# A ring of ten weight chunks, and x added to the output product by VectorE

**Profiler page.** How to read it: one execution, slowest core, us unless ns; L and a number is a source line. 1 busy time by engine, 2 the same in 40 slices (tenths; PEclk the granted TensorE clock), 3 DMA queues, 4 the chain that set the end, 5 groups by cost and what they waited for, 6 DMA issues and landing times.

```text
span 1190.8 us, 13530 instructions
## 1 busy us (share of the span) xinstructions
PE 1123.2 (94%) x5463; PEld 494.4 (42%) x5463; DVE 258.7 (22%) x537; ACT 177.1 (15%) x386; POOL 24.3 (2%) x47
## 2 busy tenths in 40 slices
PE   7999999989999999999999999999999999999996
PEld 6988778633333333333333333333333333333331
DVE  1435665332111112211111111111111111111112
ACT  2422331021111111111111111111111111111112
POOL 0430000000000000000000000000000000000000
PEclk9999999999999999999999999999999999999999
DMA  9653524757999999999999999999999999999994
GB/s 315 239 168 147 212 71 142 281 230 292 430 430 431 432 432 431 432 432 432 432 432 432 432 432 431 431 432 431 432 432 432 432 431 432 432 431 431 431 428 208
DMA packets 51762, 440.85 MB, mean 370 GB/s; under 512 B 9862, under 2 KB 11192, under 8 KB 27160
## 3 DMA queue, kind: packets, MB, share of 16 engines
q1 hardware_dynamic: 50836, 438.94, 88.3%
q0 software_dynamic: 528, 0.92, 0.3%
q10 hardware_dynamic: 372, 0.62, 0.2%
HBM read 439.02 MB, written 1.05 MB: 370 GB/s over the span
## 4 chain that ended last, share of the span: by engine, by line
PE 60%; DMA 32%; DVE 5%; ACT 1%; issue 1%; DVEq 0%; SPq 0%; ACTq 0%
PE ps L860 35%; DMA ring<-in_w_gate_up 31%; PE ps L537 9%; PE ps L777 2%; PE ps L793 2%; DVE a_sb L1414 2%; PE ps L881 2%; DVE g_sb L1410 1%; DVE g_sb L1406 1%; PE ps L583 1%; PE ps L912 1%; ACT s_sb L1108 1%; PE ps L874 1%; PE ps L709 1%; PE ps L600 1%
## 5 line engine op out<-in xcount | busy, mean ns | idle before, releaser
L860 PE MATMUL ps<-ring,xe 128*64 128x512 f32 x2048 | 453.7, 594 | 34.6 <-DMA ring<-in_w_gate_up 34.6
L860 PEld LDWEIGHTS ps<-ring,xe 128*64 128x64 f32 x2048 | 143.9, 137 | 326.3 <-issue 245.4
L860 PE MATMUL ps<-ring,aT 128*64 128x512 f32 x1024 | 226.8, 595 | 0.0
L1406 DVE TENSOR_SCALAR g_sb<-ps 128x512 f32<-128x512 f32 x32 | 22.1, 692 | 760.7 <-PE ps L860 760.7
L860 PEld LDWEIGHTS ps<-ring,aT 128*64 128x64 f32 x1024 | 70.7, 137 | 133.9 <-issue 133.1
L537 PE MATMUL ps<-bufB,raw 128*128 128x256 f32 x512 | 112.8, 379 | 0.0
L537 PEld LDWEIGHTS ps<-bufB,raw 128*128 128x128 f32 x512 | 96.3, 190 | 12.6
L1108 ACT ACTIVATE s_sb<-g_sb 128x512 f32<-128x512 f32 x32 | 20.1, 629 | 505.7 <-DVE g_sb L1406 505.7
L881 PE MATMUL ps<-y_sb,scat 64*128 64x512 f32 x264 | 74.2, 640 | 0.7 <-ACT y_sb L1118 0.7
L860 PE MATMUL ps<-bufB,onehot 128*64 128x512 f32 x256 | 61.8, 604 | 1.0 <-DVE onehot L1387 1.0
L1118 ACT ACTIVATE y_sb<-ps 128x512 f32<-128x512 f32 x32 | 19.1, 597 | 206.8 <-PE ps L860 206.8
(11 more groups left out here) (225 smaller groups left out, 598.7 us busy)
## 6 DMA issues: line engine op xcount, KB each, us to landing
ring<-in_w_gate_up SPq DMA_DIRECT2D x128, 2048.0 KB, 30.5
ring<-in_w_down SPq DMA_DIRECT2D x64, 2048.0 KB, 35.0
raw<-in_w_in SPq DMA_DIRECT2D x18, 1024.0 KB, 7.2
raw<-in_w_out SPq DMA_DIRECT2D x4, 1024.0 KB, 4.9
raw<-in_w_mem_kv SPq DMA_DIRECT2D x2, 1024.0 KB, 6.5
raw<-in_w_up_nsa SPq DMA_DIRECT2D x4, 512.0 KB, 6.3
raw<-in_w_in SPq DMA_DIRECT2D x2, 560.0 KB, 12.2
x_sb<-in_x SPq DMA_DIRECT2D x2, 512.0 KB, 4.2
```

Of the source, the lines that this page charges most:

```text
L860: m = pe.matmul(ps[SLOTS * h:SLOTS * (h + 1), bank, :], lhs, rhs[:, 512 * h:512 * (h + 1)], start=start, stop=True, skip_group_check=True)
L1406: dve.tensor_scalar(g_sb[:, :], ps[:, GATE_BANK, :], LIMIT, None, ALU.min).then_inc(e_g, 1)
```

**Old kernel.**

| what | value |
| --- | --- |
| median of 3 runs (lowest, highest) | 1194.0 us (1193.66, 1197.03) |
| time of the profiled execution | 1193.1 us |
| its span | 1190.8 us |
| PE, weight loads, DVE, ACT busy | 94%, 42%, 22%, 15% |
| chain that ended last | PE 60%, DMA 32%, DVE 5%, ACT 1% |
| mean granted clock of PE | 0.997 |
| DMA rate in most slices of the expert stage | 430 to 432 GB/s |
| one expert in the chain, 285.40 to 528.08 us | 26.97 us (9 experts) |
| load of a ring chunk, issue to landing, median | 30.5 us (gate and up), 35.0 us (down) |

**Reference program.**

```python
x = x + merged @ w_out[l]                       # merged: gated sum of three mixers
x = x + moe_ffn(rms_norm(x, norm_ffn[l]), ...)
return rms_norm(x, norm_final)

def moe_ffn(h, ...):
    logits = h @ w_router + b_router
    top_val, top_idx = lax.top_k(logits, 4)
    weights = softmax(top_val)
    for e in range(32):
        y = clamped_swiglu(h @ w_gate_up[e] + b_gate_up[e]) @ w_down[e] + b_down[e]
        out = out + combine[:, e:e + 1] * y     # combine: the weights, 0 where not chosen
```

**Change tried.** The ring has ten slots. Slots 8 and 9 lie outside the ring's tile: slot 8 over buffers of the attention, slot 9 over `onsa`, `opool`, `omem` and `x_sb`. Chunk 8 is asked for after chunk 4, chunk 9 when x has been read for the last time. PE's `add_x` in front of the product is gone: VectorE adds x to the product in place in `x_sb`, then scales; PE later copies the sum back into the banks (`keep_sum`) in four places among the router's steps. ScalarE squares the sum from `x_sb`. The loop is unrolled by ten, with two experts behind it; columns of `pos` and `wgt` are laid out with a pitch of 40. The temporaries of the experts lie over `bufA`, `gffn`, `eq4` and the new `accT`. The load of norm_final goes from ScalarE's queue before the experts to SyncE's queue behind the last weight chunk.

```diff
-NCOL = ROUNDS * NE
+NCOL = (ROUNDS - 1) * 40 + NE
-RING = 8
-SHARED = SLOTS_OF_CHUNK * RING - RAW
-UNROLL = 4
+RING = 10
+LOW = 8
+SHARED = SLOTS_OF_CHUNK * LOW - RAW
+UNROLL = 10
+LEFT = NE % UNROLL
+PITCH = 40
...
+        chunks = [ring[:, i] for i in range(LOW)]
+        chunks += [sb("chunk8", [P, 4, D], at=top[0])[:, :, :], sb("chunk9", [P, 4, D], at=late_at)[:, :, :]]
...
@@ SyncE
             sp.wait_ge(s_mrg, 4)
-            for i in range(3, SHARED // 2):
-                load_chunk(sp, 0, i, i)
-            for j in range(SHARED // 2, RING):
+            load_first(sp, 3)
+            load_first(sp, 4)
+            load_first(sp, 8)
+            for j in range(SHARED // 2, LOW):
                 for i in range(2):
                     computed(sp, last_use(*CHUNKS[len(CHUNKS) - RAW + 2 * j - SHARED + i]))
-                load_chunk(sp, j // EXPERT_CHUNKS, j % EXPERT_CHUNKS, j)
+                load_first(sp, j)
+            sp.wait_ge(s_xadd, 1)
+            load_first(sp, 9)
...
-            for j in range(UNROLL * EXPERT_CHUNKS - RING):
-                load_next(more_rounds * NE + (NE - UNROLL), j)
+            for j in range(LEFT * EXPERT_CHUNKS - RING):
+                load_next(more_rounds * (PITCH // UNROLL) + NE // UNROLL, j)
+            sp.wait_ge(e_mul, more_rounds * (PITCH * EXPERT_CHUNKS) + (NE * EXPERT_CHUNKS - 4))
+            sp.dma_start(gfin[:, :], ins["norm_final"].partition_broadcast(P)).then_inc(s_gf, 16)
...
@@ TensorE
-            def add_x(b):
-
-                o = start(pe, f"acc{b}")
-                pe.matmul(o[:, :], ident, x_sb[:, b // 2, 512 * (b % 2):512 * (b % 2) + 512], start=True, stop=False,
-                          skip_group_check=True)
+            def keep_sum(b):
+
+                pe.wait_ge(s_hx, b + 1)
+                m = pe.matmul(ps[:, JOBS[f"acc{b}"][0], :], ident, x_sb[:, b // 2, 512 * (b % 2):512 * (b % 2) + 512],
+                              start=True, stop=True, skip_group_check=True)
+                if b == 3:
+                    m.then_inc(s_xadd, 1)
...
-            for b in range(4):
-                add_x(b)
             product(0, range(KD))
...
             product(3, range(6, KD))
+            keep_sum(0)
             turn_sum(1, 1)
             part_logits(1, 0)
             part_logits(1, 1)
             logits(1)
+            keep_sum(1)
+            keep_sum(2)
...
             m.then_inc(full_of("cnt"), 1)
+            keep_sum(3)
...
@@ ScalarE
-                    act.wait_ge(s_h2, 2 * t + half + 1)
+                    act.wait_ge(s_hx, 2 * t + half + 1)
...
-            act.wait_ge(s_bparts, 16 * 12)
-            act.dma_start(gfin[:, :], ins["norm_final"].partition_broadcast(P)).then_inc(s_gf, 16)
...
@@ VectorE
-                dve.tensor_tensor(h2[:, t, at], o, gffn[:, at], ALU.mult).then_inc(s_h2, 1)
+                dve.tensor_tensor(x_sb[:, t, at], o, x_sb[:, t, at], ALU.add).then_inc(s_hx, 1)
+                dve.wait_ge(s_hx, 2 * t + half + 1)
+                dve.tensor_tensor(h2[:, t, at], x_sb[:, t, at], gffn[:, at], ALU.mult).then_inc(s_h2, 1)
...
@@ every engine's loop over the experts
-            with pe.Fori(0, more_rounds * (NE // UNROLL) + (NE // UNROLL - 1)) as i:
+            with pe.Fori(0, more_rounds * (PITCH // UNROLL) + NE // UNROLL) as i:
                 for q in range(UNROLL):
-                    expert(i * UNROLL + q, q, False)
+                    expert(i, q, False)
```

More of the change, by code:

```diff
@@ L119 @@
 EXPERT_CHUNKS = 6
-RING = 8
-SHARED = SLOTS_OF_CHUNK * RING - RAW
-UNROLL = 4
+RING = 10
[4 more added lines that the diff above has]
+PITCH = 40
 GATE_BANK, UP_BANK, TOKEN_BANK, Y_BANK = 4, 5, 6, 7
-assert len(CHUNKS) % RAW == 0 and UNROLL * EXPERT_CHUNKS % RING == 0 and NE % UNROLL == 0
+assert len(CHUNKS) % RAW == 0 and UNROLL * EXPERT_CHUNKS % RING == 0 and PITCH % UNROLL == 0 and LEFT
 def job_order():
@@ L240, in build @@
         stat = sb("stat", [P, 40])
-        gfin_at = top[0]
-        gfin = sb("gfin", [P, D])
-        bpart, = stacked(gfin_at, 4 * D, ("bpart", [P, 3, 512], BF16))
+        turn_at = top[0]
+        accT = sb("accT", [P, 2, 4, P])
         def const(name):
@@ L253, in build @@
         ring_at = top[0]
-        ring = sb("ring", [P, RING, 4, D])
+        ring = sb("ring", [P, LOW, 4, D])
+        gfin = sb("gfin", [P, D], at=ring_at + 2 * 7 * slot_bytes)
         raw = sb("raw", [P, RAW, 4, 512], at=ring_at + SHARED * slot_bytes)
@@ L275, in build @@
         omem = sb("omem", [P, 2, T])
-        pbuf_at = top[0]
+        x_sb = sb("x_sb", [P, NT, D])
+        chunks = [ring[:, i] for i in range(LOW)]
+        chunks += [sb("chunk8", [P, 4, D], at=top[0])[:, :, :], sb("chunk9", [P, 4, D], at=late_at)[:, :, :]]
         pbuf = sb("pbuf", [P, 3, 2, 512])
@@ L279, in build @@
         pcT = sb("pcT", [P, 2, T])
-        x_sb = sb("x_sb", [P, NT, D])
-        late_end = top[0]
         bufA_at = top[0]
@@ L285, in build @@
         vcol = sb("vcol", [P, 96])
-        ones, diag, rbs = stacked(gfin_at, 4 * D, ("ones", [P, P]), ("diag", [P, NT, P]), ("rbs", [P, T]))
+        ones, diag, rbs = stacked(turn_at, 4 * D, ("ones", [P, P]), ("diag", [P, NT, P]), ("rbs", [P, T]))
         w2 = sb("w2", [P, HD])
@@ L302, in build @@
         selb = sb("selb", [P, NT, NE], BF16)
+        eq_at = top[0]
         eq4 = sb("eq4", [P, NT, TOPK, NE])
@@ L307, in build @@
         cstage, = stacked(gffn_at, 4 * D, ("cstage", [P, NCONST - NF]))
-        accT, lgp, xjunk = stacked(pbuf_at, 4 * 3 * 2 * 512, ("accT", [P, NT, KD, P]), ("lgp", [P, NT, P]),
-                            ("xjunk", [P, 512]))
+        bpart, = stacked(gffn_at, 4 * D, ("bpart", [P, 3, 512], BF16))
+        lgp = sb("lgp", [P, NT, P])
+        xjunk = sb("xjunk", [P, 512], BF16)
+        xe, xg, aT, g_sb = stacked(
+            bufA_at, 8 * D, ("xe", [P, 4, 2, SLOTS]), ("xg", [P, 512]), ("aT", [P, 4, 2, SLOTS]), ("g_sb", [P, 512]))
+        s_sb, u_sb = stacked(gffn_at, 4 * D, ("s_sb", [P, 512]), ("u_sb", [P, 512]))
+        a_sb, = stacked(gffn_at, 2 * D, ("a_sb", [P, 512]))
+        y_sb, scat = stacked(turn_at, 4 * D, ("y_sb", [P, 512]), ("scat", [P, 2, T]))
+        gw, = stacked(eq_at, 2 * D, ("gw", [P, 2, NT, P]))
+        onehot = sb("onehot", [P, NT, SLOTS])
         assert top[0] <= nc.sbuf_usable_end, (top[0], nc.sbuf_usable_end)
[L313 to L316, removed]
         xn = bufA[:, :].rearrange("p (t d) -> p t d", t=NT)
@@ L338, in build @@
         ring_landed = [sem(f"ring_landed{i}") for i in range(RING)]
+        s_xadd = sem("x_added")
         s_ident, s_const, s_cst1 = sem("in_ident"), sem("in_const"), sem("in_const_rope")
@@ L352, in build @@
         s_mrg, s_h2, s_val = sem("merged_ready"), sem("sum_copied"), sem("values_used")
+        s_hx = sem("x_added_to_sum")
         s_bparts = sem("bias_parts")
@@ L420, in load_chunk, with load_first, chunk_landed, expert_of @@
             src = src[e] if isinstance(e, int) else src[bass.ds(e, 1)].rearrange("a p k n -> (a p) k n")
[L421 to L432, removed]
+            return eng.dma_start(chunks[s].rearrange("p k n -> p (k n)"), src[:, k, :]).then_inc(ring_landed[s], 16)
+        def load_first(eng, j):
+            return load_chunk(eng, j // EXPERT_CHUNKS, j % EXPERT_CHUNKS, j)
+        def chunk_landed(eng, b, q, i):
+            j = EXPERT_CHUNKS * q + i
+            eng.wait_ge(ring_landed[j % RING], b * (16 * EXPERT_CHUNKS * UNROLL // RING) + 16 * (j // RING + 1))
+            return chunks[j % RING]
+        def expert_of(n):
+            return n if isinstance(n, int) else (n % PITCH) % NE
         def y_out(t):
@@ L474, in _ @@
                     computed(sp, "kcvc")
-                    load_chunk(sp, 0, 0, 0)
+                    load_first(sp, 0)
                 if (w, i) == ("mg5", 0):
@@ L481, in _ @@
                     computed(sp, "ct")
-                    load_chunk(sp, 0, 1, 1)
+                    load_first(sp, 1)
                 if c >= RAW:
@@ L499, in _, with load_next @@
             computed(sp, f"S{NU - 1}1")
-            load_chunk(sp, 0, 2, 2)
+            load_first(sp, 2)
             computed(sp, f"o{pair_of(NU - 1)}")
             sp.wait_ge(s_mrg, 4)
-            for i in range(3, SHARED // 2):
-                load_chunk(sp, 0, i, i)
-            for j in range(SHARED // 2, RING):
+            load_first(sp, 3)
+            load_first(sp, 4)
+            load_first(sp, 8)
+            for j in range(SHARED // 2, LOW):
                 for i in range(2):
                     computed(sp, last_use(*CHUNKS[len(CHUNKS) - RAW + 2 * j - SHARED + i]))
-                load_chunk(sp, j // EXPERT_CHUNKS, j % EXPERT_CHUNKS, j)
[L510 to L514, removed]
+                load_first(sp, j)
+            sp.wait_ge(s_xadd, 1)
+            load_first(sp, 9)
+            def load_next(b, j):
+                e = b * UNROLL + (j + RING) // EXPERT_CHUNKS
+                sp.wait_ge(e_mul, b * (UNROLL * EXPERT_CHUNKS) + (j + 1))
```

(88 more changed lines are left out.)

**Predicted.** The prediction took weight transfers to bound the last half, the end being set by when they become continuous and by the chunks then in SBUF. 1194.0 - 9.7 - 2.7 - 0.5 = 1181.1 us; predicted 1181.0 us, range 1177.0 to 1186.0.

**Outcome.** The edit hardly moved the run time (-0.21%).

| what | before | changed |
| --- | --- | --- |
| median of 17 runs each (lowest, highest) | 1194.78 us (1193.01, 1197.03) | 1192.71 us (1190.23, 1194.09) |
| ratio, with its 95% interval | | 0.9979 (0.9972 to 0.9986) |
| profiled execution: time, span | 1193.1, 1190.8 us | 1191.2, 1188.7 us |
| first free ring slot asked for | 275.77 us | 271.25 us |
| weight queue, 300 to 1150 us | 366.37 MB | 362.88 MB |

The change made the kernel 2 us faster where 13 were forecast. What was to happen ahead of the continuous stream of weights did happen. This is the busy time by stretch of the changed kernel, with the columns of the earlier trace rows: the DMA share in 245 to 250 us is 1.00 in place of 0.00, that of 265 to 275 us has risen, and the granted clock in 265 to 270 us is 1.00 in place of 0.66.

The account below looks back on a forecast made before the run.

Parts of the forecast that it names:

- What bounds the kernel: Over the last half: weight transfers bind; PE alone needs 26.97 us an expert against 29.17, so a free PE is worth nothing.
- Two chunks loaded in idle time, 9.7 us: Before the continuous stream: chunks 8 and 9 land while the DMA engines stand idle, 2 x 4.86 = 9.7 us.
- First slot free 2.7 us earlier, and 0.5 more from the clock: Around the router: 3.43 us for PE's x additions less 0.7 for DVE; busier PE in 265 to 270 us, 0.5 of 1.5.
- one chunk of 2 MB costs 4.86 us: Chain of waits, last half: two experts take 58.35 us, so a chunk costs 58.35 / 12 = 4.86 us.
- The strongest way to slower: Ten-expert loop body: instruction loads stall behind a ten-chunk queue (48.6 us), three or four places; about 1205 us, slower 0.04.
- The load of norm_final behind the last weights: At the end: the norm_final load moves behind the last weights, where it has time.
- the products with the down biases two experts before the end: Near the end: the bdn products take 3.65 us, against 4.4 us of slack.

**Why the prediction was wrong.**

The prediction was 1181.0 us (1177 to 1186); the kernel took 1192.7 us, ratio 0.9979. **The main cause: the changed kernel puts the ring 384 bytes further on, 128 bytes past a multiple of 256, and its loop body of ten experts is fetched again at each turn. Both act on the weight stream that sets the end.** The kernel before with the ring, and so all that lies behind it, moved by 384 bytes and nothing else took 1201.1 us against 1195.0 (+6.1). The kernel before with a body of sixteen took 1199.9 against 1194.2 (+5.7). In the changed kernel, moving the ring 128 bytes on gave 1185.7 us, and a body of five on top of that place gave 1180.0. The stream alone, from its 2000th packet of 16 KB to its last, took 870.7 us in the changed kernel, 864.4 with the ring moved, and 858.7 with a body of five as well, as much as before the change (858.8). Of a lead of 14.2 us, some 6 were lost to the place and some 5 to the fetches.

- **What bounds the kernel** (the prediction: the weight transfers, once the stream is continuous; a free TensorE is worth nothing there): right. The stalls of TensorE where the loop turns, 11.6 us in two turns (2.40 + 3.97 at 537 us, 2.00 + 3.22 at 824 us), left the transfers busy: the DMA share was 1.00 and 0.99 there. Stalls of the same kind (2.15 + 3.62 us at the first turn) stand in the changed kernel with the ring moved, which was 9.3 us faster than the kernel before. TensorE alone needs 26.96 us an expert (242.68 us for nine).
- **Two chunks loaded in idle time, 9.7 us**: right, though its reason was wrong in one place. In 245 to 250 us the DMA engines of the kernel before were idle because the chunks 6 and 7 waited for the last slots of the w_out weights (they are asked for from 249.79 us on); not all eight had been loaded. The share there went from 0.00 to 1.00. With the body of five, a first slot 4.4 us earlier plus 9.7 us make 14.1, and 14.2 were measured.
- **First slot free 2.7 us earlier, and 0.5 more from the clock**: it was 4.5 (275.77 to 271.25 us). The last scaling of VectorE came 3.2 us earlier where 2.7 were expected. The first gather, 3.35 us before and 1.94 after, gave 1.4 more, of which the prediction had taken 0.5 of a possible 1.5. The granted clock in 265 to 270 us was 1.00 in place of 0.66. TensorE had been busy for 4.34 of the 5 us ahead of it, 1.9 of them with the copies of the sum, where it was 1.66 before. The three profiles without the copies have a stretch at half clock (1.2 GHz) that begins between 262 and 266 us, and the five with them have none there; no run has the copies alone, so their part in it is not shown by itself.
- **The step that failed: "one chunk of 2 MB costs 4.86 us", carried over to the changed kernel as if the stream's pace could not change.** It is a property of the program. In the changed kernel the packets of 16 KB took 615 ns in place of 611, and 3.49 MB less weight moved from 300 to 1150 us, 8.1 us. About 5.5 of these are the place (the kernel before with the ring moved: 366.37 - 363.93 = 2.44 MB, 5.7 us), and 2.6 the fetches (changed, ring moved: 1.11 MB less).
- **The strongest way to slower that the prediction named, instruction loads of the longer body**: the mechanism was named and real, but slower as a whole was given 4 chances in 100, and its price, 1205 us, was sought in stalls of TensorE behind the queue of transfers (1181.1 + 48.6 - 25 is about 1205 for one such stall, where three or four were named). It lies in the DMA engines instead: 34 instruction packets in place of 6 in the stream, and engines that end apart. Half of them were busy some 8 us longer than the others at the end, which delayed the chunks that TensorE waits for by about 4 us more (6.1 us of lead left, 2.1 arrived). The profile's row of instruction packets, 19 packets or 0.31 MB for the whole kernel before, could have told it: that is too little for 32 experts at a packet each, so the body of four stayed in place, and whether ten would was the open question.
- **The load of norm_final behind the last weights, and the products with the down biases two experts before the end**: no cost, as forecast. With the body of five nothing of the lead was lost there.

Two statements of the Trainium skill bear on this. "DMA: Bandwidth & Descriptors", section "How a descriptor splits into AXI transactions", says that a descriptor is split into transactions of 256 bytes, and that for one that does not start at a multiple of 256 bytes the first transaction starts at the boundary below, so that the bytes before its start are fetched and still cost beats of 32 bytes. That is said of the bytes that are read; here it was the destination that moved. Carried over to it, 16 KB starting at 128 would cost 516 beats in place of 512, an estimate of 0.8%. The runs agree in direction and size of the mean: 614.8 ns against 611.1, 0.6%. They do not agree with a fixed price of each packet: in the changed kernel 99% of the packets that began from 275 to 288 us took 611 or 612 ns at the same misplaced addresses with the engines just as busy, and later ones are spread, half of them between 612 and 616 ns.

"Runtime: NRT & Kernel Launch", section "Instruction fetch mechanics", gives TensorE room for 2048 instructions, filled in blocks of 16 KB or 256 instructions. The trace agrees in the size of the packets (16 KB). One came in about 27 us in the changed kernel, the time of one expert; by the page's figures a body of ten would then be some 2560 instructions and one of five some 1280, an estimate, and the one of five was not fetched again while the one of ten was. The same section calls the cost of crossing a block mostly hidden, and says that a taken branch whose target is outside the current two pages forces a fetch. Here that doesn't hold: the kernel before, whose body of four is some four blocks by the same estimate, fetched nothing from about 353 to 1067 us, and the fetches of the long bodies cost 5 to 6 us of 1194.

What stays open:

- Why a ring that starts 128 bytes past a multiple of 256 is slower. The first packets of the continuous stream still took 611 ns there, as said above. The instruction packets, which do not go to the ring, took longer too: a mean of 1.07 us in each of the three kernels that have the ring at 43648, against 0.93 or 0.94 us in the four that have it at 43264 or 43776.
- Whether the rule is a multiple of 256. Only three places were measured, 43264, 43776 and 43648. The padding also moves every buffer behind the ring by as much, and no run moved the ring alone.
- Why the fetches fall on only half of the engines, or let half of them fall behind. The record doesn't name the engine of a packet.
- The split between the two causes is known to a microsecond or so, since the ratios' intervals are 0.2 to 0.5% wide; the stream alone gives 6.3 and 5.7 us.

**What to carry to other kernels.**

Where a kernel is bound by a stream of transfers, the time of a chunk is to be read again after every change of layout: a ring that moved by 384 bytes cost 6.1 us, where two more slots brought some 9.7. Try such buffers at a multiple of 256 bytes: both places that were fast here are one, and 128 bytes of padding were enough. Compare the instruction packets in the queue table before and after a loop is made longer: here bodies of four and five experts were fetched once, and one of ten took from the stream at every turn. An edit meant to undo one thing can undo two, as the third small buffer here moved the ring back; a table of addresses beside the times is what showed it.

**What the runs showed of the hardware.**

- Loads of 16 KB a partition into SBUF took a mean of 611.1 ns a packet from 400 to 1100 us with the ring at byte 43264 (0 modulo 256) and 614.8 ns at 43648 (128 modulo 256), with all 16 engines busy: 0.6%, and 6.1 us for the kernel.
- Instruction packets of 16 KB share the DMA engines with the weights. 23 more of them in the stream (29 in place of 6) took 1.00 MB from it and left half of the engines behind: in the last stretches the DMA share went 1.00, 0.71, 0.30 where it had gone 1.04, 0.20, and eight engines ended 6 us after the others.
- A loop body of four or five experts was not fetched again at its turns (5 or 6 instruction packets from 300 to 1150 us), one of ten was (34), with stalls of TensorE of 6.4 and 5.2 us at the two turns.
- With copies of 6 matmul records in TensorE's waits (busy 4.34 us of 260 to 265 us in place of 1.66), the granted clock was 1.00 in 265 to 270 us where it had been 0.66, and the eight matmul records of the first gather took 1.94 us in place of 3.35.
